# Loading all of the next layer's input projection during the expert output stage, instead of its first chunk alone

**Profiler page.** The page is one execution under the profiler, slowest core; times in us unless marked ns, Lnnn a source line. Parts: engine busy times, 40 slices in busy tenths (PEclk is TensorE's granted clock), DMA queues, the critical chain, the costliest instruction groups (busy, mean ns, idle before and its releaser), DMA issues.

```text
span 1621.5 us, 31846 instructions
## 1 busy us (share of the span) xinstructions
PE 1589.9 (98%) x11548; PEld 1548.6 (96%) x11548; DVE 1065.9 (66%) x2517; ACT 544.5 (34%) x1424; POOL 698.2 (43%) x556
## 2 busy tenths in 40 slices
PE   7999999999999999999999999999999999999998
PEld 6888999999999998999978889999999999999998
DVE  4783789688886653444357847996888866544443
ACT  5675521655554000000067754226555530000000
POOL 6615614455553433343165266045535535333431
PEclk9999999999999999999999999999999999999999
DMA  9026279899999999999881252889999999999996
GB/s 359 7 100 260 92 283 338 313 409 409 409 410 387 368 409 409 410 409 410 337 290 52 98 216 92 314 332 337 410 410 409 409 360 392 410 409 410 409 410 274
DMA packets 141942, 525.77 MB, mean 324 GB/s; under 512 B 16160, under 2 KB 19744, under 8 KB 139424
## 3 DMA queue, kind: packets, MB, share of 16 engines
q1 hardware_dynamic: 86336, 322.57, 51.1%
q0 software_dynamic: 55520, 202.14, 31.8%
HBM read 523.60 MB, written 1.05 MB: 324 GB/s over the span
## 4 chain that ended last, share of the span: by engine, by line
PE 89%; DMA 4%; DVE 3%; ACT 2%; issue 1%; POOL 1%; SPq 0%; DVEq 0%; ACTq 0%; POOLq 0%
PE ps L618 87%; DMA ring<-in_peer_v 2%; PE ps L615 2%; DMA nat<-in_peer_v 1%; ACT grid L298 0%; DVE grid L1401 0%; DVE negmax L1405 0%; DMA x<-in_x 0%; DVE grid L1454 0%; ACT grid L970 0%; DVE x L1459 0%; ACT grid L1069 0%; ACT wh L1006 0%; POOL wl L587 0%; ACT grid L956 0%
## 5 line engine op out<-in xcount | busy, mean ns | idle before, releaser
L618 PE MATMUL ps<-grid,ring 128*128 128x160 f32 (+1 forms) x3712 | 523.3, 299 | 3.2 <-DMA ring<-in_peer_v 2.1
L618 PE MATMUL ps<-grid,nat 128*128 128x160 f32 (+1 forms) x3712 | 522.6, 299 | 2.1 <-DMA nat<-in_peer_v 1.2
L618 PEld LDWEIGHTS ps<-grid,ring 128*128 128x128 f32 x3712 | 508.7, 190 | 6.5 <-issue 6.3
L618 PEld LDWEIGHTS ps<-grid,nat 128*128 128x128 f32 x3712 | 508.7, 190 | 4.4 <-issue 4.4
L1683 DVE SCALAR_TENSOR_TENSOR grid<-grid,amount 128x1024 f32<-128x1024 f32 x96 | 123.3, 1285 | 151.0 <-DMA grid<-in_peer_v,lists 150.2
L600 POOL DMA_INDIRECT gath_a<-in_u_rows,lists x96 | 131.0, 1365 | 178.8 <-DVE dots L1652 124.0
L1683 DVE SCALAR_TENSOR_TENSOR grid<-gath_a,amount,grid 128x1024 f32<-128x1024 f32 x94 | 120.8, 1285 | 130.3 <-DMA gath_a<-in_peer_v,lists 128.9
L600 POOL DMA_INDIRECT gath_a<-in_peer_v,lists x96 | 112.9, 1176 | 205.6 <-PE ps L618 131.5
L580 POOL TENSOR_TENSOR wl<-grid,wh 128x512 fp32r<-128x512 f32 (+2 forms) x128 | 143.3, 1144 | 119.9 <-ACT wh L1006 98.3
L600 POOL DMA_INDIRECT grid<-in_peer_v,lists x96 | 108.4, 1129 | 175.2 <-PE ps L618 113.4
L1006 ACT ACTIVATE wh<-grid 128x512 fp32r<-128x512 f32 (+2 forms) x128 | 68.1, 575 | 321.6 <-PE ps L618 321.4
(11 more groups left out here) (198 smaller groups left out, 1767.4 us busy)
## 6 DMA issues: line engine op xcount, KB each, us to landing
nat<-in_peer_v SPq DMA_DIRECT2D x128, 512.0 KB, 13.6
ring<-in_peer_v SPq DMA_DIRECT2D x128, 512.0 KB, 13.5
nat<-in_peer_u SPq DMA_DIRECT2D x104, 512.0 KB, 7.4
ring<-in_peer_u SPq DMA_DIRECT2D x104, 512.0 KB, 7.2
grid<-in_peer_u SPq DMA_DIRECT2D x48, 512.0 KB, 6.0
grid<-in_peer_wq SPq DMA_DIRECT2D x8, 2048.0 KB, 10.0
grid<-in_w_out SPq DMA_DIRECT2D x2, 4096.0 KB, 13.3
grid<-in_w_in SPq DMA_DIRECT2D x3, 2048.0 KB, 16.6
```

The costliest lines, as they stand in the source:

```text
L618: return nc.tensor.matmul(dst, a, b, start=first, stop=last)
```

**Starting point.**

| what | value |
|---|---|
| time, median of 3 runs | 1622.85 us (1620.86 to 1623.32) |
| profiled execution, its own time | 1623.32 us |
| its span in the profile | 1621.5 us |
| TensorE matmul busy | 1589.9 us (98%) |
| VectorE, GpSimd, ScalarE busy | 1065.9, 698.2, 544.5 us (66%, 43%, 34%) |
| DMA over the span | 525.77 MB, mean 324 GB/s |
| granted TensorE clock in each of the 40 slices | 0.9 or more |

**Task.**

```python
for l in range(DEPTH):                                   # DEPTH = 2
    h = rms_norm(x, norm_mix[l]) @ w_in[l]               # 256 x 1024 @ 1024 x 2400
    ...                                                  # four mixers give `heads`
    x = x + heads.reshape(B, S, D_MIX) @ w_out[l]
    x = x + peer_ffn(rms_norm(x, norm_ffn[l]), peer_wq[l], peer_keys[l], peer_u[l], peer_v[l])

def block(hb):                                           # inside peer_ffn, 128 tokens
    ...                                                  # idx, gate: the best 16 experts of each of 8 heads
    act = gelu(einsum('td,thkd->thk', hb, u_tab[idx]))
    return einsum('thk,thkd->td', gate * act, v_tab[idx])
```

**Patch.** The constant that let only chunk 0 of `w_in` be loaded in the V stage is gone. Now all 48 parts are candidates: after each V fetch, SyncE issues the first part on the list whose place is free, at most one for each fetch. `grid8` takes columns 0 to 20479 of the tile `grid`; block n of V frees 160 columns. Three parts of `win[4]` and all eight of `win[5]` (128 KB each) lie behind it and are free from the start; those of `win[1]`, `win[2]` and `win[3]` (256 KB each) come free between blocks 47 and 120; five parts of `win[4]` stay for the end.

```diff
@@ -62,7 +62,6 @@
-CHUNKS_IN_V = 1
@@ -549,7 +548,7 @@
                     else:
                         load_small(l + 1)
-                        parts_left = [w for w in WIN_PARTS if w[0] < CHUNKS_IN_V]
+                        parts_left = list(WIN_PARTS)
                         for q in range(1, NO):
                             for s in range(OCT):
                                 sp.wait_ge(y_done, past[y_done] + q * OCT + (s + 1 - OCT))
@@ -561,7 +560,7 @@
                                         parts_left.remove(w)
                                         break
                         sp.wait_ge(y_done, past[y_done] + NK)
-                        for w in parts_left + [w for w in WIN_PARTS if w[0] >= CHUNKS_IN_V]:
+                        for w in parts_left:
                             load_in_part(l + 1, *w[0:2])
```

**Forecast.** The prediction took saturated DMA engines, with TensorE nearly always busy, to bound layer 0's V stage: 1622.85 us plus 18.9 us of added transfers less 8 us hidden gives about 1634 us, range 1628 to 1641 us.

**Effect.** Run time went up by 1.1%.

The changed kernel takes 1639.88 us (median of 5 runs, 1639.84 to 1640.81), the kernel before 1622.85 us (1620.86 to 1624.42): 17.0 us more, a ratio of 1.0108 with a 95% interval from 1.0097 to 1.0119. The profiled execution has a span of 1637.4 us. The whole kernel still moves 525.77 MB; only the place of 7.73 MB in it is new.

A forecast was written before the change was run, and what follows sets the result against it.

The forecast's parts named there:

- the stage is bound by DMA and TensorE together: Layer 0's V stage: TensorE nearly always busy and DMA engines saturated, share 1.03 at 409 GB/s.
- transfers put into it come back almost one for one: V stage: chunk 0's 3.5 us of transfers set against TensorE idle for 4.3 us in layer 0, 0.9 in layer 1.
- 35 more parts of `w_in`: Parts moved into layer 0's V stage: 7.73 MB, adding 18.9 us of DMA at 409 GB/s.
- 8 us of this would hide in the idle DMA at the stage's end: End of layer 0's V stage: idle DMA from about 803 to 813 us hides some 8 us, leaving 11 us.
- At most 0.5 us was to come back at the layer boundary: Layer boundary: 40 parts become 5, but no TensorE wait for `w_in` appears; at most 0.5 us back.
- The strongest way to the other side: V stage: gathers yield to SyncE's queue, slip into idle 803 to 813 us; 1622 us; chances 0.04 faster, 0.07 same.

**Why the prediction was right in direction and short in size.**

The kernel took 1639.88 us, 17.0 us more than before, where 1634 us, 11 us more, was predicted; the stated range, 1628 to 1641 us, held it by 1 us.

The main cause: layer 0's output stage, which streams the 128 blocks of `peer_v` (the V blocks), already keeps the DMA engines full (share 1.03 at 409 GB/s), so the bytes of `w_in` loaded in it delay V blocks, and TensorE waits for those. The stage, from the fetch into the first slot that a V block leaves to the first transposition behind the last block, went from 283.8 to 302.1 us. TensorE's recorded waits for V blocks went from 3.3 to 15.1 us, and the gaps between its weight loads, which take the V blocks, from 7.6 to 24.8 us. Six kernels that differ in what they load there, or from which queue, show the stage growing with the bytes, within 1.6 us of their price at 409 GB/s (each stage from one profiled execution; with no part loaded, without TensorE's wait behind the last block):

| parts of `w_in` loaded in the stage | MB | stage, us | beyond none, us | MB at 409 GB/s, us |
|---|---|---|---|---|
| none | 0 | 278.9 | | |
| chunk 0 (before) | 1.44 | 283.8 | 4.9 | 3.5 |
| chunks 0, 4, 5 | 2.88 | 286.8 | 7.9 | 7.0 |
| chunks 0 to 3 | 7.73 | 296.3 | 17.4 | 18.9 |
| all but five parts (the change) | 9.17 | 302.1 | 23.1 | 22.4 |
| the same, issued by ScalarE on its own queue | 9.17 | 301.4 | 22.5 | 22.4 |

Point by point:

- That the stage is bound by DMA and TensorE together, and that transfers put into it come back almost one for one, was right. It had been read from layer 0 against layer 1 in the kernel before, which differ there by `w_in`'s first column chunk, chunk 0, alone: 4.3 us of idle TensorE against 0.9 us, for 3.5 us of transfers.
- That 35 more parts of `w_in`, 7.73 MB or 18.9 us at 409 GB/s, are added, was right.
- That 8 us of this would hide in the idle DMA at the stage's end was the step that failed. About 2 us did: transfers used to end 10.4 us ahead of the stage's end and now end 8.5 us ahead. 18.9 less 2 is close to the 17.0 us that the medians show. In the trace the transfers took 20.2 us longer rather than 18.9, and the stage 18.2 us. The idle end isn't spare room that the queue flows into. The last V block can't be fetched before the block eight ahead of it has left its slot, some 17 us ahead of the end, and GpSimd's gathers of single rows of `peer_v` stop by count at block 118; from there on little is left to transfer, however late the stage is. The gathers moved with the blocks: VectorE's last addition of a gathered row begins 13.5 us ahead of the stage's end before and 14.4 us after. With the gathers paced to end at block 122, so that an estimated 3.5 us of their transfers fall into that end, the changed kernel's stage fell from 302.1 to 299.0 us and its time to 1.0077 of the kernel before, from 1.0108.
- At most 0.5 us was to come back at the layer boundary. It was nothing: the matmul that waits longest there for its weights stands 19.86 us behind the stage's end before and after.
- The strongest way to the other side, that gathers give way to SyncE's queue and slip into the idle end, didn't happen, for the same reason: they are paced by the count of blocks, and they stay with it.
- Two other causes were ruled out. The parts don't hurt by standing between V fetches in SyncE's queue: issued by ScalarE on its own queue, they cost the same (1.0114 against 1.0108 of the kernel before). Nor is it the burst of eleven 128 KB parts in the stage's first blocks, although TensorE is idle for 6.7 us right behind it in the changed kernel: with these parts and chunk 0 alone the stage grew by only 3.0 us, and the kernel by 3.2 to 6.3 us, since later waits were then smaller (1.3 us against 4.3 between 580 and 660 us).

With no part at all in the stage it is shortest, 278.9 us, and yet the kernel took 1627.48 us against 1620.97 us: TensorE then waits 8.4 us, since ScalarE takes the first weights of chunk 0 ahead of copying the stage's result out of PSUM (TensorE's result memory), and while it stands idle the granted clock falls from 1.00 to 0.50. So chunk 0 earns its place there, and the rest doesn't, since in the kernel before no wait of TensorE hung on it.

**What to carry to other kernels.**

Before moving a load earlier, ask two things of the profile: does any wait end on it where it is now, and are the DMA engines idle where it is to go? A load that nobody waits for has nothing to give, and in a stage whose DMA share is full, as here, it costs about its bytes at the stage's bandwidth, on either of the two queues tried. Idle DMA at the end of a stage counts as room only for transfers that can be issued then; where slots or counts release them, look at what releases the last one.

**What the runs showed of the hardware that was not expected.**

- SyncE's issues of transfers took longer while the burst of parts was queued behind V fetches. In the changed kernel the issue of a V fetch, usually 0.33 us, rose to 1.60 us (timeline of SyncE), and one took 5.6 us. Why was not tried. With the parts on ScalarE's queue no issue of a V fetch took more than 0.34 us, and the stage was only 0.6 us shorter, so the long issues were not the cause of the loss.

```profile
546.32 0.33 SPq L519 DMA_DIRECT2D nat<-in_peer_v  x1
546.69 0.91 SPq L470 DMA_DIRECT2D grid<-in_w_in  x1
548.50 0.99 SPq L519 DMA_DIRECT2D nat<-in_peer_v  x1
549.53 1.89 SPq L470 DMA_DIRECT2D grid<-in_w_in  x1
551.46 1.60 SPq L519 DMA_DIRECT2D nat<-in_peer_v  x1
553.10 2.51 SPq L470 DMA_DIRECT2D grid<-in_w_in  x1
```

- Where parts with rows of 1 KB go beside blocks with rows of 4 KB, the rate is a little lower at a full share: 402 GB/s from 540 to 580 us with chunks 4 and 5 in the stage, 410 GB/s from 580 to 620 us. The row length as its cause was not tried alone.
